# Tail of a feed-forward block: which token tiles are stored by adding DMAs, where two weight sums are formed, and where the low parts live

**Trace summary.** How to read it: one execution, slowest core, us unless ns; L and a number is a source line. 1 busy time by engine, 2 the same in 40 slices (tenths; PEclk the granted TensorE clock), 3 DMA queues, 4 the chain that set the end, 5 groups by cost and what they waited for, 6 DMA issues and landing times.

```text
span 780.2 us, 9927 instructions
## 1 busy us (share of the span) xinstructions
PE 766.6 (98%) x3640; PEld 641.7 (82%) x3640; DVE 527.1 (68%) x881; ACT 365.1 (47%) x609; POOL 62.7 (8%) x115
## 2 busy tenths in 40 slices
PE   7999999999999999999999999999999999999995
PEld 6888888888888888888888998888888788878874
DVE  5723667787776336885635769845895579758897
ACT  4522656665656734232325545544443344334533
POOL 2000000122323003000001200000000000000004
PEclk9999999999999999999999999999999999999998
DMA  8333232221222631426331453136003720162005
GB/s 296 103 115 107 60 103 68 68 81 56 83 79 82 189 106 57 119 71 243 108 108 55 162 183 115 51 128 227 27 1 89 255 88 1 55 219 105 0 1 108
DMA packets 92156, 81.34 MB, mean 104 GB/s; under 512 B 2896, under 2 KB 77648, under 8 KB 92112
## 3 DMA queue, kind: packets, MB, share of 16 engines
q1 hardware_dynamic: 90864, 79.70, 31.7%
q0 software_dynamic: 576, 1.05, 1.0%
q10 hardware_dynamic: 672, 0.01, 0.0%
HBM read 77.60 MB, written 3.15 MB: 103 GB/s over the span
## 4 chain that ended last, share of the span: by engine, by line
PE 96%; DVE 1%; DMA 1%; ACT 0%; DVEq 0%; issue 0%; POOL 0%; SPq 0%; ACTq 0%; POOLq 0%
PE acc L1414 28%; PE acc L1416 28%; PE acc L1415 28%; PE aux L1415 2%; PE aux L1416 2%; PE aux L1414 2%; PE aux L1527 1%; PE aux L1526 1%; DMA g_pre<-in_norm_mix_pre 1%; PE aux L1536 1%; PE aux L1601 1%; PE acc L1555 1%; PE acc L1552 1%; PE aux L1509 1%; PE aux L1456 1%; DVE x L974 0%
## 5 line engine op out<-in xcount | busy, mean ns | idle before, releaser
L1414 PE MATMUL acc<-actB_hi,w_hi 128*128 128x512 f32 (+1 forms) x544 | 207.2, 381 | 0.8 <-DVE sum L1357 0.8
L1416 PE MATMUL acc<-actB_hi,w_lo 128*128 128x512 f32 (+1 forms) x544 | 205.3, 377 | 0.0
L1415 PE MATMUL acc<-actB_lo,w_hi 128*128 128x512 f32 (+1 forms) x544 | 205.0, 377 | 0.0
L955 DVE TENSOR_TENSOR w_lo<-w_raw,w_hi 128x1024 fp32r<-128x1024 f32 x72 | 87.7, 1223 | 83.2 <-ACT w_hi L673 82.6
L1414 PEld LDWEIGHTS acc<-actB_hi,w_hi 128*128 128x128 f32 x544 | 102.4, 188 | 19.7 <-DVE w_lo L1233 1.6
L1416 PEld LDWEIGHTS acc<-actB_hi,w_lo 128*128 128x128 f32 x544 | 102.4, 188 | 19.0
L1415 PEld LDWEIGHTS acc<-actB_lo,w_hi 128*128 128x128 f32 x544 | 102.5, 188 | 18.1
L673 ACT ACTIVATE w_hi<-w_raw 128x1024 fp32r<-128x1024 f32 x72 | 75.5, 1052 | 71.1 <-PE acc L1416 68.8
L1414 PE MATMUL acc<-w_hi,actB_hi 128*128 128x512 f32 x160 | 62.7, 392 | 1.4 <-DVE actB_lo L965 1.3
L1416 PE MATMUL acc<-w_hi,op_lo 128*128 128x512 f32 x160 | 63.5, 397 | 0.0
L1415 PE MATMUL acc<-w_lo,op_hi 128*128 128x512 f32 x160 | 63.4, 396 | 0.0
(11 more groups left out here) (192 smaller groups left out, 1296.9 us busy)
## 6 DMA issues: line engine op xcount, KB each, us to landing
w_raw<-in_w_in SPq DMA_DIRECT2D x44, 512.0 KB, 3.8
w_raw<-in_w_ff_in SPq DMA_DIRECT2D x32, 512.0 KB, 4.1
down_raw<-in_w_ff_out SPq DMA_DIRECT2D x16, 1024.0 KB, 6.7
w_raw<-in_w_b SPq DMA_DIRECT2D x8, 512.0 KB, 3.6
w_raw<-in_w_a SPq DMA_DIRECT2D x8, 512.0 KB, 3.7
w_raw<-in_w_o SPq DMA_DIRECT2D x8, 512.0 KB, 3.9
x<-in_x SPq DMA_DIRECT2D x4, 512.0 KB, 7.7
x<-in_x SPq DMA_DIRECT2D x1, 2048.0 KB, 8.6
```

What stands on the lines that cost most here:

```text
L955: nc.vector.tensor_tensor(w_lo[:, j], w_raw[:, j], w_hi[:, j].bitcast(F32), ALU.subtract).then_inc(lo_made, 1)
L1414: nc.tensor.matmul(o, a_hi, b_hi, start=first, stop=False)
L1415: nc.tensor.matmul(o, a_hi, b_lo, start=False, stop=False)
L1416: return nc.tensor.matmul(o, a_lo, b_hi, start=False, stop=last)
```

**Timings so far.**

| | before |
|---|---|
| measured, median of 3 | 781.8 us |
| profiled execution, own time | 781.92 us |
| its span | 780.2 us |
| PE (matmul) busy | 766.6 us, 98% |
| DVE (VectorE) busy | 527.1 us, 68% |
| ACT (ScalarE) busy | 365.1 us, 47% |
| POOL (GpSimd) busy | 62.7 us, 8% |
| chain that ended last | PE 96%, DVE 1%, DMA 1% |
| mean granted TensorE clock | 0.997 |

**Reference program.**

```python
def hybrid_layer(x, ...):                      # x: (1, 512, 1024) float32
    ...                                        # token mixers, merged
    x = x + rms_norm(merged @ w_o, norm_mix_post)
    hf = rms_norm(x, norm_ff_pre)
    ff = jnp.square(jax.nn.relu(hf @ w_ff_in)) @ w_ff_out   # 1024 -> 4096 -> 1024
    return x + rms_norm(ff, norm_ff_post)      # mean of squares over 1024, eps 1e-6
```

**Modification.**

- Token tile 3 is no longer stored ahead and added to by DMAs: it takes the way of tiles 0 and 1 (`gain`, `add_x1`, a plain store). Tile 2 keeps the adding DMAs. Six plain stores follow instead of four.
- The sums T3a and T3b are formed with T1a and T1b, at units 2 and 4 of the chunk, instead of at unit 6 (T3a) and in P1's turn of the list of products (T3b).
- In chunks 1 and 2, VectorE takes the first bank of P2 before it makes the low part that stood ahead of it.
- ScalarE squares sum6 in the turn of P4 instead of P3.
- The order of VectorE at the end is new: tile 3 whole comes before the gain of tile 0, and `add_x1(0, 1)` moves behind the last merge.
- The low parts of the operand sums move to the region behind `op_hi`, `g_ff_post` moves to the other region, and the second region is smaller by 3,072 elements for each partition.

```diff
--- before.py
+++ after.py
@@ -87,7 +87,7 @@
 LAST_TWO = [(CHUNKS - 1, "P3"), (CHUNKS - 1, "P2")]
 LEFT = {"P1": 0, "P2": 1, "P4": 2, "P5": 3, "P6": 4, "P7": 5, "P3": 6}
 ROTATING = ["P1", "P6", "P4", "P2"]
-SUMS = ["T1a", "T1b", "T3a", "T2a", "T2b", "T3b", "T4a", "T4b"]
+SUMS = ["T1a", "T3a", "T1b", "T3b", "T2a", "T2b", "T4a", "T4b"]
 
 
 def item(c, n):
@@ -293,8 +293,9 @@
         with ExitStack() as a:
             actA_hi, actA_lo = group(a, [("actA_hi", [P, KT, S], F32R), ("actA_lo", [P, KT, S], F32R)])
         with ExitStack() as a:
-            op_hi, g_ff_post = group(a, [("op_hi", [P, PAIRS, 7, 2 * P], F32R), ("g_ff_post", [P, D], F32)])
-        ctx.enter_context(nc.sbuf_tensor("region_a", [P, 2 * KT * S], F32))
+            op_hi, op_lo_sums = group(a, [("op_hi", [P, PAIRS, 7, 2 * P], F32R),
+                                          ("op_lo_sums", [P, PAIRS, 4, 2 * P], F32R)])
+        ctx.enter_context(nc.sbuf_tensor("region_a", [P, PAIRS * 11 * 2 * P], F32))
 
 
         w_raw = keep("w_raw", [P, SLOTS, UNIT])
@@ -351,13 +352,13 @@
             with ExitStack() as b:
                 junk_wo, g_mix_post, g_ff_pre = group(b, [
                     ("junk_wo", [P, D], F32), ("g_mix_post", [P, D], F32), ("g_ff_pre", [P, D], F32)])
-            sum1, sum6, sum4, sum2, s_raw, ff_act, op_lo, down_raw = group(a, [
+            sum1, sum6, sum4, sum2, s_raw, ff_act, op_lo, g_ff_post, down_raw = group(a, [
                 ("sum1", [P, 2, COL], F32), ("sum6", [P, 2, COL], F32), ("sum4", [P, 2, COL], F32),
                 ("sum2", [P, 2, COL], F32), ("s_raw", [P, 4, 2 * P], F32), ("ff_act", [P, 4, S], F32),
-                ("op_lo", [P, PAIRS, 7, 2 * P], F32R), ("down_raw", [P, PAIRS, 2, D], F32)])
+                ("op_lo", [P, PAIRS, 3, 2 * P], F32R), ("g_ff_post", [P, D], F32), ("down_raw", [P, PAIRS, 2, D], F32)])
         with ExitStack() as a:
-            _, mix = group(a, [("pad3", [P, 22528], F32), ("mix", [P, TT, D], F32)])
-        ctx.enter_context(nc.sbuf_tensor("region_b", [P, 26624], F32))
+            _, mix = group(a, [("pad3", [P, 19456], F32), ("mix", [P, TT, D], F32)])
+        ctx.enter_context(nc.sbuf_tensor("region_b", [P, 23552], F32))
 
         acc = ctx.enter_context(nc.psum_tensor("acc", [P, 4, COL], F32))
         aux = ctx.enter_context(nc.psum_tensor("aux", [P, 4, COL], F32))
@@ -538,16 +539,15 @@
                 load_up(c * FF_UNITS + 7)
                 load_down(c, 3)
                 if c == 0:
-                    for t in (2, 3):
-                        sp.wait_ge(x1_made, t + 1)
-                        sp.dma_start(out_v[:, t], x1[:, t]).then_inc(x1_stored, 16)
+                    sp.wait_ge(x1_made, 3)
+                    sp.dma_start(out_v[:, 2], x1[:, 2]).then_inc(x1_stored, 16)
                     sp.wait_ge(pe_done, UNIT_DONE[U_FF - 1])
                     sp.dma_start(g_ff_post[:], norm_ff_post[0:1, :].to_broadcast([P, D])).then_inc(g_ff_in, 16)
-            for n, (t, h) in enumerate(((0, 1), (0, 0), (1, 1), (1, 0))):
+            for n, (t, h) in enumerate(((3, 1), (3, 0), (0, 1), (0, 0), (1, 1), (1, 0))):
                 cols = slice(h * COL, (h + 1) * COL)
                 sp.wait_ge(y_made, n + 1)
                 sp.dma_start(out_v[:, t, cols], x1[:, t, cols]).then_inc(stored, 16)
-            sp.wait_ge(stored, 16 * 4)
+            sp.wait_ge(stored, 16 * 6)
 
 
         @block.gpsimd
@@ -651,16 +651,14 @@
             ff_half(slice(2, 4), 2)
             ff_rstd(2, 3)
             ff_rstd(3, 4)
-            pool.wait_ge(x1_stored, 16 * 2)
+            pool.wait_ge(x1_stored, 16)
             add_out(0, sum6[:, 0], 2, 1)
             add_out(1, sum4[:, 0], 2, 0)
             ff_half(slice(0, 1), 5)
             ff_rstd(0, 6)
-            add_out(2, sum6[:, 1], 3, 1)
-            add_out(3, sum4[:, 1], 3, 0)
             ff_half(slice(1, 2), 7)
             ff_rstd(1, 8)
-            pool.wait_ge(added, 16 * 4)
+            pool.wait_ge(added, 16 * 2)
 
 
         @block.scalar
@@ -928,10 +926,11 @@
                         for p in range(2):
                             act.wait_ge(pe_done, BANK_DONE[U_FF + product_item(c, name, 1), p])
                             nc.scalar.activation(dst[:, p], acc[:, p], ACT.Copy).then_inc(taken, 1)
+                    if c == CHUNKS - 1 and name == "P4":
+                        for p in range(2):
+                            ff_square(p, sum6[:, p], 1, 2 + p)
                     hi_ahead(product_item(c, name, 1))
                     if c == CHUNKS - 1 and name == "P3":
-                        for p in range(2):
-                            ff_square(p, sum6[:, p], 1, 2 + p)
                         for p in range(2):
                             ff_square(2 + p, sum4[:, p], 0, 2 + p)
             for p in range(2):
@@ -1248,8 +1247,8 @@
                 if name[:2] == "T1":
                     dve.wait_ge(down_loaded[2 * h], 16 * (c + 1))
                     dve.wait_ge(down_loaded[2 * h + 1], 16 * (c + 1))
-                if name[:2] in ("T2", "T4"):
-                    made = {"T2": "T1", "T4": "T2"}[name[:2]] + name[2]
+                if name[:2] in ("T2", "T3", "T4"):
+                    made = {"T2": "T1", "T3": "T1", "T4": "T2"}[name[:2]] + name[2]
                     dve.wait_ge(t_made, c * len(SUMS) + SUMS.index(made) + 1)
                 nc.vector.tensor_tensor(o, x, y, ALU.subtract).then_inc(t_made, 1)
 
@@ -1283,10 +1282,10 @@
                                                 ALU.subtract).then_inc(s_made, 1)
                         if n == 2:
                             weight_sum(c, "T1a")
+                            weight_sum(c, "T3a")
                         if n == 4:
                             weight_sum(c, "T1b")
-                        if n == 6:
-                            weight_sum(c, "T3a")
+                            weight_sum(c, "T3b")
                         if n == 0 and last:
                             dve.wait_ge(taken, 8 * c)
                             merge(sum2[:], sum2[:], sum1[:])
@@ -1313,7 +1312,7 @@
                                                 ALU.subtract).then_inc(op_lo_made, 1)
                         dve.wait_ge(op_hi_made, 3 * (c * PAIRS + j) + 3)
                         dve.wait_ge(s_made, count + 4)
-                        nc.vector.tensor_tensor(op_lo[:, j, 3:7].rearrange("p a s -> p (a s)"),
+                        nc.vector.tensor_tensor(op_lo_sums[:, j].rearrange("p a s -> p (a s)"),
                                                 s_raw[:].rearrange("p a s -> p (a s)"),
                                                 op_hi[:, j, 3:7].rearrange("p a s -> p (a s)").bitcast(F32),
                                                 ALU.subtract).then_inc(op_lo_made, 1)
@@ -1323,7 +1322,7 @@
 
                 def scale(o, half, t):
 
-                    dve.wait_ge(rstd_ff, {2: 1, 3: 2}[t])
+                    dve.wait_ge(rstd_ff, 1)
                     nc.vector.scalar_tensor_tensor(o, o, rstd[:, 4, t:t + 1],
                                                    g_ff_post[:, half * COL:(half + 1) * COL],
                                                    ALU.mult, ALU.mult).then_inc(scaled, 1)
@@ -1331,15 +1330,15 @@
                 def gain(src, half, t):
 
                     cols = slice(half * COL, (half + 1) * COL)
-                    dve.wait_ge(ff_ready, {(1, 0): 5, (0, 0): 6, (1, 1): 7, (0, 1): 8}[half, t])
+                    dve.wait_ge(ff_ready, {(1, 3): 2, (0, 3): 4, (1, 0): 5, (0, 0): 6, (1, 1): 7, (0, 1): 8}[half, t])
                     nc.vector.tensor_tensor(down_raw[:, t, 0, cols], src, g_ff_post[:, cols],
                                             ALU.mult).then_inc(gained, 1)
 
                 def add_x1(t, h):
 
                     cols = slice(h * COL, (h + 1) * COL)
-                    dve.wait_ge(rstd_ff, 3 + t)
-                    dve.wait_ge(gained, {(0, 1): 1, (0, 0): 2, (1, 1): 3, (1, 0): 4}[t, h])
+                    dve.wait_ge(rstd_ff, {3: 2, 0: 3, 1: 4}[t])
+                    dve.wait_ge(gained, {(3, 1): 1, (3, 0): 2, (0, 1): 3, (0, 0): 4, (1, 1): 5, (1, 0): 6}[t, h])
                     nc.vector.scalar_tensor_tensor(x1[:, t, cols], down_raw[:, t, 0, cols], rstd[:, 4, t:t + 1],
                                                    x1[:, t, cols], ALU.mult, ALU.add).then_inc(y_made, 1)
 
@@ -1347,14 +1346,17 @@
                     at = FF_UNITS + 2 * PRODUCTS.index(name)
                     for made in {8: ["T2b"], 10: ["T4a"]}.get(at, []):
                         weight_sum(c, made)
-                    lo_ahead(item(c, at))
-                    for made in {8: ["T3b"], 10: ["T4b"]}.get(at, []):
-                        weight_sum(c, made)
+                    if name != "P2" or c == 0 or last:
+                        lo_ahead(item(c, at))
+                    if at == 10:
+                        weight_sum(c, "T4b")
                     if 0 < c and not last and name in ROTATING:
```

(15 more changed lines are left out.)

**Forecast.** TensorE was taken to bound the kernel from 455 us to the end. Two waits removed save 0.8 us, another 0.35 us is eaten by the tail: 781.8 less 0.8, given as 780.9 us, between 779.0 and 782.8 us.

**Effect.** New time over old: 0.9956, so close to no change.

The kernel after took 778.14 us (median of 5 runs, 777.92 to 778.35), against 781.78 us before (median of 5). The ratio is 0.9956, with a 95% interval from 0.9944 to 0.9968: 0.44% faster, about 3.5 us. The forecast was 780.9 us, at most 0.9 us of gain, in a range from 779.0 us. A gain of over 0.3% had been given a chance of 0.15.

The account below looks back on a forecast made before the run.

Parts of the forecast that it names:

- The move of the low parts: New place in memory for the low parts of the operand sums; the prediction gave it no term and no size.
- The rival, less work of VectorE beside TensorE: Layout run's rival: VectorE's new order shortens TensorE's passes, so layout alone keeps 0.231 us, 781.7 us; no chance given.
- The two waits at the start of a chunk: TensorE waits twice 0.4 us for P2's bank; taking the first bank ahead of the low part should save 0.8 us.
- Moving T3b out of the list of products: In the last products, frees 1.14 us of VectorE, so a late low part comes sooner and TensorE's 0.35 us idle goes.
- The tail: At the kernel's end, VectorE's longer list makes the last merge 0.4 us later than TensorE would allow, eating the 0.35 us.
- The fear that six plain stores queue behind one another: At the end, queued stores plus a last merge delayed a full microsecond more than counted: 783.5 us; chance of slower 0.08.
- The sum itself: Whole kernel: 781.8 less 0.8, given as about 780.9 us, 0.1%.

Follow-up runs that it names:

- the tail alone: Kernel before with only its end changed: tile 3 by multiply-add and plain stores, sum6 squared earlier, VectorE's last work reordered; 781.44 us, ratio 0.9997.

**Why the prediction was right in its direction and wrong in its size.**

The main cause of the outcome is two parts of about 1.3 us each when made alone, the new place of the low parts and VectorE's new order at P2; the forecast had the first not at all and the second too small. In the kernel after, TensorE's stretch, from the first pass of the first product to its end, is 284.55 us instead of 287.89 us, 3.34 us shorter. Of these, 1.71 us come from the place of the low parts, 1.31 us from the new order at P2 and 0.55 us from two stalls in the last chunk, less 0.23 us of a new wait in chunk 0. The remaining 0.24 us of the 3.6 us between the two spans lies behind TensorE's end.

- **The move of the low parts was taken to cost and bring nothing.** No term of the sum held it. It was the step that failed most. With the new layout alone the kernel took 780.49 us, ratio 0.9984 (0.9972 to 0.9997), and TensorE's stretch became 1.27 us shorter. In all of the change it brings more: P5, P6, P7 and P3, the four products that read the moved low parts, take 5.44 us instead of 5.55 us, 16 products by 0.107 us, 1.71 us. With only the other three low parts moved, P1, P2 and P4 became the fast ones and P5, P6, P7, P3 kept 5.55 us; so the place of the low part is the cause. The rival, less work of VectorE beside TensorE, is out, since the layout alone leaves that work as it was. The early T3 sums alone, which changed only VectorE's work, left the spacing at 0.231 us. The Trainium skill, page "SBUF — State Buffer", section "SBUF: two separate sides", says that TensorE's port never waits for another engine's. By that rule VectorE's work can't change the spacing, and the runs agree.

- **The two waits at the start of a chunk were priced by their idle time, 0.8 us.** The mechanism was right and the term too small. With the new order at P2 alone the kernel took 780.28 us, ratio 0.9980 (0.9970 to 0.9990), and TensorE's stretch became 1.31 us shorter. A wait of 0.39 us delays the first pass of the unit by 0.54 us, because passes of 0.40 us start every 0.23 us and a wait lets that overlap run empty, and the pass behind it by another 0.09 us.

- **Moving T3b out of the list of products was to end one stall of 0.35 us.** It ends that one, which had cost the passes only 0.19 us, and one more that the forecast hadn't seen, 0.28 us ahead of P6 in the last chunk with 0.08 us at the pass behind it, where the first pass waits for the merge of P1's bank. With the T3 sums early alone TensorE's stretch was 0.35 us shorter and the time 781.31 us, ratio 0.9992 (0.9982 to 1.0001), since chunk 0 took 0.17 us back (0.23 us in the kernel after). Together with the layout it is worth more: the layout alone makes TensorE wait longer in the last chunk (0.23 and 0.51 us where 0.35 us stood), and in the kernel after these waits are gone. The four parts alone shorten TensorE's stretch by 1.27, 1.31, 0.35 and 0.0 us, 2.9 us together; all at once shorten it by 3.34 us. The difference fits this, but no run had the two without the rest.

- **The tail was to take about 0.35 us of the gain back, because VectorE's longer list delays the last merge by 0.4 us.** That loss didn't come. In the kernel after the last merge starts 0.14 us behind TensorE's end (768.87 less 768.73), against 0.04 us before. Two effects were not counted. GpSimd's last root takes 0.96 us instead of 0.57 us, as it now starts under two multiply-adds of VectorE. And the last stores land sooner: from the end of the last multiply-add to the end of the span it takes 3.1 us, where the forecast kept the 3.9 us of the kernel before and held that tile 3's adding DMAs had no part in them. With the tail alone these nearly cancel, 8.1 us from TensorE's end to the end of the span as before, and the kernel took 781.44 us, ratio 0.9997 (0.9987 to 1.0008). In the kernel after it is 7.9 us. So the part that stands first in the description of the change brought nothing that can be measured in the times.

- **The fear that six plain stores queue behind one another didn't come true**: their median from issue to landing fell from 3.6 us to 2.3 us in the kernel after.

- **The sum itself** came to 781.8 less 0.8, which is 781.0 us and not 780.9 us. This changes nothing in the account.

The product of the four ratios (0.9984, 0.9980, 0.9992, 0.9997) is 0.9953, against 0.9956 (0.9944 to 0.9968) measured for the whole: within their intervals the parts account for the result.

**What to carry to other kernels.**

Where TensorE is busy without a break, look at the spacing of its passes by operand, not only at its waits: a form of a pass with a mean of 397 ns beside like ones of 389 ns is a gain that no list of waits shows. Price a wait of a pipelined engine by the distance between the starts on both sides of it, less the usual spacing, and not by its idle time. And when one of two engines that run neck and neck gets faster, ask what the other frees for it: the layout alone gained 1.71 us in the passes and 1.27 us at the end, until VectorE's list was shortened too.

**What the runs showed of the hardware that was not expected.**

- Where an operand lies inside a partition of the on-chip memory changes TensorE's speed. Counted in the order of the declarations, the low parts lay from about 159 KiB on in the kernel before and lie at 92 to 108 KiB after the move. A pass of 512 columns starts 0.227 us after the one ahead when all its operands are near, a group of three takes 0.693 us instead of 0.680 us when one of its three weight operands is far, and 0.696 to 0.698 us when all three are, from about 175 KiB on. As a moving operand far tiles cost as much (0.233 us for a pass). Where between 108 and 159 KiB it begins, and why, wasn't tried and stays open, and so does whether the place or the distance to the other operand of the pass counts.
- The Trainium skill, page "TensorE: Matmul & The Clock Gate", section "Back-to-back issue gap", has the gap of single matmuls at full clock as N / 2.4 + 2.5 ns, 216 ns for 512 columns as an estimate by that formula, and about 131 ns for 512 columns in a sustained stream of weight loads and matmuls. This kernel is such a stream, and its traces, at a granted clock of 1.00, show 227 ns at best, and a dependence on the operand's place, 231 to 233 ns; the measurement decides.
- A pass behind a wait lasted 0.47 us instead of 0.39 us, and the next started 0.31 us behind it instead of 0.22 us (at 605.91 and 743.90 us of the kernel before).
- GpSimd's root of 128x1 took 0.57 us, and 0.96 us where it started while VectorE was running multiply-adds or scalings of 128x512 (774.32 and 765.72 us of the kernel before).
- With the tail alone, plain stores of 256 KB landed after 4.0 us (median of two) while adding DMAs were under way, and after 2.0 us (median of four) behind them.
